# Spreading the products of two recurrent chains over six points of a step

### What does this kernel compute?

```python
def step(state, xs):
    q_i, k_i, u_i, w_i, attn_i, gc_i = xs
    v_new = u_i - jnp.einsum('bhcd,bhde->bhce', w_i, state)
    ...
    g_last = gc_i[..., -1]
    state = (state * jnp.exp(g_last)[..., None, None]
             + jnp.einsum('bhcd,bhce->bhde', k_i * jnp.exp(g_last[..., None] - gc_i)[..., None], v_new))
    return state, o_i
```

### Which lines change?

TensorE has the two lanes' products at six points among the fills instead of in pairs at three. VectorE does both parts of its other work ahead of both state updates. The second level-64 product goes from gap 8 to 9, the key turns from 11 and 12 to 13 and 14, and the value turns from 16 and 17 to 18 and 19.

```diff
@@ VectorE
                         beside(s, 2 * i)
+                        beside(s, 2 * i + 1)
                         if s > 0 and i < HALF_NC - 1:
                             next_state(s - 1, HALF_NC + i)
-                        beside(s, 2 * i + 1)
                         if s < NH:
                             next_state(s, i)
@@ TensorE, fill
-                        if gap == 8:
+                        if gap == 9:
                             level64_second(s + 1)
-                        if gap == 11:
+                        if gap == 13:
                             key_turn(s + 1, 0)
-                        if gap == 12:
+                        if gap == 14:
                             key_turn(s + 1, 1)
-                        if gap == 16:
+                        if gap == 18:
                             value_turn(s + 1, 0)
-                        if gap == 17:
+                        if gap == 19:
                             value_turn(s + 1, 1)
@@ TensorE, the steps
                         if s > 0:
                             read(s - 1, HALF_NC + i)
+                        fill(s, 6 * i)
                         if s < NH and i > 0:
                             read(s, i)
-                        fill(s, 6 * i)
                         fill(s, 6 * i + 1)
                         if s > 0:
                             solve(s - 1, HALF_NC + i)
+                        fill(s, 6 * i + 2)
                         if s < NH:
                             solve(s, i)
-                        fill(s, 6 * i + 2)
                         fill(s, 6 * i + 3)
                         if s > 0:
                             carry(s - 1, HALF_NC + i)
+                        fill(s, 6 * i + 4)
                         if s < NH:
                             carry(s, i)
-                        fill(s, 6 * i + 4)
                         fill(s, 6 * i + 5)
```

### What does the profiler show before the change?

How to read it: one execution, slowest core, us unless ns; L and a number is a source line. 1 busy time by engine, 2 the same in 40 slices (tenths; PEclk the granted TensorE clock), 3 DMA queues, 4 the chain that set the end, 5 groups by cost and what they waited for, 6 DMA issues and landing times.

```text
span 602.9 us, 8667 instructions; the slowest of 8 cores (593.6 to 602.9 us)
## 1 busy us (share of the span) xinstructions
PE 535.7 (89%) x3262; PEld 414.3 (69%) x3262; DVE 396.7 (66%) x684; ACT 325.5 (54%) x530; POOL 266.2 (44%) x221
## 2 busy tenths in 40 slices
PE   3569999998899979998999997999989999898883
PEld 1235777787788868775777666877777777686762
DVE  1797479777768998778999959434535434444432
ACT  3633456654564671676777756343454445547652
POOL 0765333433425267998888844330101101104561
PEclk9779999999999999999999989799999999999998
DMA  8502335343542513312212011012113022302530
GB/s 208 194 0 71 105 108 181 142 117 112 180 164 79 186 37 96 98 60 98 48 56 53 1 43 41 11 63 59 49 38 88 8 78 72 86 1 71 176 103 35
DMA packets 38457, 51.49 MB, mean 85 GB/s; under 512 B 25552, under 2 KB 27024, under 8 KB 38416
## 3 DMA queue, kind: packets, MB, share of 16 engines
q1 hardware_dynamic: 38416, 50.94, 27.6%
HBM read 47.22 MB, written 3.70 MB: 84 GB/s over the span
## 4 chain that ended last, share of the span: by engine, by line
PE 50%; DVE 16%; POOL 10%; ACT 8%; DMA 7%; issue 7%; SPq 1%; DVEq 0%; ACTq 0%; POOLq 0%
PE pp L1553 15%; PE pp L1575 9%; POOL w_lo L623 6%; PE pair L1591 4%; PE pp L1701 3%; PE pair L1655 3%; DMA work<-in_w_q 3%; DVE work L1105 3%; ACT w_hi L729 3%; DVE work L1169 2%; PE pair L1910 2%; PE pair L1892 2%; PE pair L1782 2%; DMA keys<-in_wab 2%; DMA w_raw<-in_w_q 2%
## 5 line engine op out<-in xcount | busy, mean ns | idle before, releaser
L623 POOL TENSOR_TENSOR w_lo<-w_raw,w_hi 128x1024 fp32r<-128x1024 f32 x28 | 68.0, 2430 | 175.5 <-ACT w_hi L729 175.5
L1553 PE MATMUL pp<-hT_hi,w_hi 128*128 128x512 f32 x256 | 105.8, 413 | 7.7 <-DVE hT_lo L1113 3.7
L1553 PE MATMUL pp<-hT_hi,w_lo 128*128 128x512 f32 x256 | 101.2, 395 | 0.0
L1553 PE MATMUL pp<-hT_lo,w_hi 128*128 128x512 f32 x256 | 100.8, 394 | 0.0
L1553 PEld LDWEIGHTS pp<-hT_hi,w_hi 128*128 128x128 f32 x256 | 48.6, 190 | 27.2 <-issue 8.6
L1326 DVE SCALAR_TENSOR_TENSOR work<-work,eglast,pair 128x128 f32<-128x128 f32 x48 | 15.9, 343 | 75.2 <-PE pair L1917 75.2
L1575 PE MATMUL pp<-hT_hi,w_hi 128*128 128x512 f32 x128 | 55.8, 436 | 3.3 <-DVE work L1169 2.1
L1553 PEld LDWEIGHTS pp<-hT_lo,w_hi 128*128 128x128 f32 x256 | 48.7, 190 | 11.0 <-issue 1.7
L1553 PEld LDWEIGHTS pp<-hT_hi,w_lo 128*128 128x128 f32 x256 | 48.7, 190 | 10.2
L1575 PE MATMUL pp<-hT_hi,w_lo 128*128 128x512 f32 x128 | 54.6, 426 | 0.0
L1575 PE MATMUL pp<-hT_lo,w_hi 128*128 128x512 f32 x128 | 52.8, 413 | 0.0
(11 more groups left out here) (253 smaller groups left out, 1306.2 us busy)
## 6 DMA issues: line engine op xcount, KB each, us to landing
grams<-in_xT SPq DMA_DIRECT2D x8, 512.0 KB, 11.7
w_raw<-in_w_k SPq DMA_DIRECT2D x8, 512.0 KB, 4.8
w_raw<-in_w_z SPq DMA_DIRECT2D x8, 512.0 KB, 4.5
work<-in_w_z SPq DMA_DIRECT2D x8, 512.0 KB, 3.4
work<-gc_rows SPq DMA_DIRECT2D x8, 512.0 KB, 4.8
w_raw<-in_w_x SPq DMA_DIRECT2D x8, 512.0 KB, 3.8
w_raw<-in_w_v SPq DMA_DIRECT2D x8, 512.0 KB, 3.4
w_raw<-in_w_o SPq DMA_DIRECT2D x8, 512.0 KB, 3.3
```

Of the source, the lines that this page charges most:

```text
L623: nc.gpsimd.tensor_tensor(w_lo[buf][:], w_raw[RAWS[unit][0]][:], w_hi[buf][:].bitcast(F32), ALU.subtract).then_inc(lo_split[buf], 1)
L1553: mm = nc.tensor.matmul(dst[:, cols], w[buf][:, d * P:(d + 1) * P], h[:, d, cols], start=(r == 0), stop=(r == PASSES * KT - 1))
```

### How long did it take before?

| what | value |
|---|---|
| median of three runs | 614.05 us (606.03 to 640.75) |
| the profiled execution | 604.72 us |
| its span on the slowest core | 602.9 us |
| TensorE busy | 535.7 us (89%) |
| VectorE busy | 396.7 us (66%) |
| ScalarE busy | 325.5 us (54%) |
| GpSimd busy | 266.2 us (44%) |
| granted TensorE clock, mean of a core | 0.969 to 0.980 |

### Did it help?

The edit cost 0.7% of the run time.

The changed kernel took 607.19 us (median of 5 runs, 605.80 to 609.93), the kernel before 606.03 us (5 runs, 602.16 to 640.75). The ratio is 1.007, with a 95% interval of 1.0045 to 1.0096: slower by 0.7%. In some executions of any of these kernels the cores of one die run at a lower clock throughout and take several per cent longer, as in the 640.75 us; all ratios leave these executions out, and all rows are from dies without it. The profiled execution of the changed kernel took 609.93 us with a span of 608.1 us.

The account below looks back on a forecast made before the run. TensorE was taken to bound the kernel from about 386 to 592 us. Waits of 8.4 us off less 4 us back gave about 4.4 us off 604.7 and 606.0 us; the forecast was 602 us, range 594 to 611.

Parts of the forecast that it names:

- The second lane's read waits 3.8 us; this wait should go: In the two-chain loop, TensorE's 3.8 us wait for the state copy goes, as VectorE's taps run ahead of both copies.
- the key turns wait 3.3 us: In the loop, the key turns' 3.3 us wait for the level-64 copy goes, since that copy ends before gap 13.
- half of the 2.6 us before the solves goes: In the loop, half of TensorE's 2.6 us wait goes, since the second lane's solve has another fill ahead.
- The level-64 product's wait stays.: Its 3.4 us wait on ScalarE stays: operand and product both come later, the right side before it by about 0.7 us.
- States that come late at the end of a step: VectorE's 1.52 us of taps delay the state copy: 0.5 us in each of six steps, 1 us more in the last.
- At full granted clock: From about 386 to 592 us, TensorE was taken as busy 188.0 of 206 us at full granted clock.
- Only its idle 18 us can be won: From about 386 to 592 us, only TensorE's idle 18 us was winnable; no product, copy or transfer is added or removed.
- the split into single products would lengthen no gap between products: On TensorE, 128-column products already follow each other and the 512-column ones without a gap that splitting would lengthen.
- The strongest way to the slower side: Both states come behind up to 3 us of VectorE's work; eight steps lose 2 us net each: 620 us.

### Why was the prediction wrong?

The prediction was 602 us, from a sum of waits that put the kernel 4.4 us below the one before (604.7 and 606.0 us less 4.4 are 600.3 and 601.6), with a range of 594 to 611 us that holds the 607.19 us measured. The direction was wrong: the kernel became 0.7% slower (1.0045 to 1.0096).

The main cause is TensorE's granted clock. The prediction took it as given, 1.00 throughout the loop of nine steps, and added up waits. In the changed kernel the clock falls to 0.50 for 3.4 us in four steps and once for 6.8 us, on all eight cores, and the mean over the loop is 0.95 on 204.3 us: 10.2 us lost. Before each of the four short falls (6.8 of the 10.2 us) stand two waits close together. The second lane's read (the second chain's product of keys by state) moved behind other products, so its right side, ScalarE's scaling of a finished head and the copy behind it come about 0.6 us late, and the level-64 product (a step of the next head's inverse) waits 0.59 us for that copy; 1.1 us of work further, the first lane's carry (the product that updates its state) waits 1.10 us for a solution that stands in ScalarE's order behind a table load and a SiLU. With that copy put ahead of the scaling, and nothing else changed, the loop fell from about 204 to 192 us at a clock of 1.00 on seven of eight cores, and the kernel to 0.9869 of the kernel before. With the two lanes' products in pairs again and the rest of the change kept it was 0.9851. With the six points alone it was 1.0059. The fifth fall, the long one near 531 us, has no such waits before it (0.21 us idle in 13 us), and its cause stays open.

Point by point:

- "The second lane's read waits 3.8 us; this wait should go", "the key turns wait 3.3 us", "half of the 2.6 us before the solves goes", 8.4 us off. Right: 0, 0 and 1.4 us, 8.3 us off.
- "The level-64 product's wait stays." Right in size, 3.4 to 3.7 us, but what it would do next to another wait wasn't asked.
- States that come late at the end of a step, 0.5 us in each of six steps and 1 us in the last, 4 us in all. The total is near, by luck: the reads' waits for an updated state were 1.2 to 1.4 us before and are 4.4 to 4.9 us now, on the cores read. But a step cost 0.21 us, five times; the rest is one wait of 0.85 us (0.59 before) at the loop's start and some 2.9 us behind 545 us, one of 1.11 us among them, where the kernel before had waited 0.83 us for a state copy.
- Missed: moving the level-64 product from ahead of three products of 512 columns to behind them took these away from between it and the carry. They had covered much of ScalarE's 1.28 + 0.63 us; without them the carries' wait grew from 1.2 to 4.8 us. With that product put back, and the rest of the change kept, it was 0.4 us. All listed waits in the loop went from 16.1 to 14.7 us, 1.4 us off and not 4.4.
- Missed, and the step that failed: the clock. "At full granted clock" was read off the kernel before and carried over. It decides the sign: 10.2 us lost turned a shorter loop (204.3 - 10.2 = 194.1 us by this estimate, for 201.0 before) into a longer one.
- "Only its idle 18 us can be won" didn't hold either. At a clock of 1.00 TensorE's busy time itself went from 183.7 us before to 179.6 us with ScalarE's copy put first, so the loop could fall by more than its listed waits.
- That the split into single products would lengthen no gap between products was right: see the last part.
- The strongest way to the slower side, states behind VectorE's work at 2 us net in each of eight steps, isn't what happened.

That the low clock of the four steps follows idle time is shown three ways: by filling the carry's wait with five spare products (loop 204.3 to 197.8 us on core 0 with more work), by taking that wait away (203.9 to 193.1 us on core 1), and by taking the other one away (203.9 to 192.0 us on core 1). With the level-64 product moved back, both waits were gathered in one, 8.1 us in five, and the clock stayed at 0.95 on the core read. Which waits bring it down isn't settled: behind single waits of 1.53 us it fell in some steps and not in others of the same core, and behind one of 32 carries' waits of 1.15 us it fell too. Nor is it settled why it fell late in the loop, near 525 us, on some cores and not on others of one execution, in the runs that had mended the rest.

### What carries over to other kernels?

Before a product is moved, list what it starts on the other engines in their own program order: here a read that moved by three products delayed a copy two engines away, and an idle engine (3.62 us) waited to scale something that nobody needed yet, while the operand of its next instruction lay ready. Where TensorE is near its limit, the clock belongs in the sum: one more wait of 0.6 us, close to one of 1.1 us, cost 1.7 us (half of 3.4 us at half rate) besides itself. A change of several parts is worth taking apart: the later places of the level and turn products and VectorE's order together gave 1.5%, and the six points ate it all.

### What did the runs show of the hardware?

- One wait of 1.10 us a step left the clock at 1.00 on all eight cores in the changed kernel with the products in pairs again; 0.59 + 1.10 us with 1.1 us of small products (64x64) between them brought it to 0.50 for 3.4 us in four steps of each core. Before the change 0.62, 0.61, 0.21 and 0.55 us of idle time stood within 7.7 us at this place, 1.99 us in all, at 1.00: the sum of idle time alone doesn't decide it. The length of a wait doesn't settle it either: with the six points alone, a wait of 1.53 us was followed by half rate in one of four steps on core 0.
- The clock also fell with TensorE all but never idle: for 6.8 us from 531 us on, after 13 us with 0.21 us of idle time, the last of them mostly products of 32x32. Why isn't known.
- Busy time may hide part of a wait. With the same instructions at a clock of 1.00, TensorE's busy time in the loop was 183.7 us in the kernel before and 179.6 us in the changed one with ScalarE's copy put ahead of its scaling. A product of 512 columns counts for 0.40 us and the next starts 0.23 us after it, so a wait behind one could show up to 0.17 us of itself as busy. By this estimate the 11 waits fewer (24 for 35) explain 1.9 of the 4.1 us; the rest isn't explained. The listed waits went down by 4.2 us (16.1 to 11.9), the loop by 9.0.
- Splitting pairs of 128-column products into single ones between large ones cost next to nothing by itself: with the level-64 wait out of the way the loop took 192.0 us at six points against 190.4 us in pairs, and its listed waits are 1.8 us longer (11.9 for 10.1).
- The ScalarE table load took 1.28 us each time it stood in these steps. The Trainium skill ("ScalarE: Activation LUTs", section "What ACT_TABLE_LOAD costs") gives about 1283 ns for the load itself and about another 1380 ns for a drain; the trace agrees with the first. The load at 429.34 us started 0.02 us after the copy ahead of it ended, and the SiLU behind it started at 430.63 us, so no such drain stands on either side of it here.
